# GpSimd scales the exponentials, TensorE turns them plainly, factors are made a pass ahead, and one activation table set serves two stages

**Profile.** The page is one execution under the profiler, slowest core; times in us unless marked ns, Lnnn a source line. Parts: engine busy times, 40 slices in busy tenths (PEclk is TensorE's granted clock), DMA queues, the critical chain, the costliest instruction groups (busy, mean ns, idle before and its releaser), DMA issues.

```text
span 2609.8 us, 33605 instructions
## 1 busy us (share of the span) xinstructions
PE 2502.1 (96%) x12996; PEld 2025.9 (78%) x12996; DVE 1305.4 (50%) x1615; ACT 1067.4 (41%) x1572; POOL 214.2 (8%) x261
## 2 busy tenths in 40 slices
PE   8988899999999989999999999999998999999998
PEld 6855688788878788776688888888867777888887
DVE  4665456577753355426636643244555554433323
ACT  3255423345551255437634332243435553533321
POOL 1101101010000000002101000010012110100000
PEclk9998999999999999999999999999999999999999
DMA  7710254245322223220025632223310011222222
GB/s 243 276 49 1 86 181 174 100 145 193 129 89 105 97 68 97 82 96 1 29 91 206 223 113 99 103 81 98 97 44 16 17 49 41 81 96 96 88 97 81
DMA packets 179141, 264.82 MB, mean 101 GB/s; under 512 B 8304, under 2 KB 127968, under 8 KB 179040
## 3 DMA queue, kind: packets, MB, share of 16 engines
q1 hardware_dynamic: 157584, 194.71, 22.7%
q0 software_dynamic: 15696, 60.30, 6.3%
q10 hardware_dynamic: 5760, 8.38, 0.9%
HBM read 257.08 MB, written 2.10 MB: 99 GB/s over the span
## 4 chain that ended last, share of the span: by engine, by line
PE 82%; DVE 8%; ACT 4%; POOL 2%; issue 2%; DMA 0%; DVEq 0%; ACTq 0%; POOLq 0%
PE ps L707 22%; PE ps L708 22%; PE ps L709 22%; PE ps L1349 3%; PE ps L907 2%; DVE wlo L2267 2%; PE ps L1463 1%; PE ps L985 1%; DVE modulated L2343 1%; PE ps L1438 1%; PE ps L1289 1%; ACT whi L1595 1%; DVE actl L2271 1%; POOL diag L3191 1%; PE ps L749 1%
## 5 line engine op out<-in xcount | busy, mean ns | idle before, releaser
L2267 DVE TENSOR_TENSOR wlo<-raw,whi 128x2048 fp32r<-128x2048 f32 x180 | 412.4, 2291 | 715.3 <-ACT whi L1595 715.3
L707 PE MATMUL ps<-acth,wlo 128*128 128x512 f32 (+1 forms) x1888 | 701.7, 372 | 23.1 <-DVE wlo L2267 13.8
L709 PE MATMUL ps<-acth,whi 128*128 128x512 f32 (+1 forms) x1888 | 695.4, 368 | 0.0
L708 PE MATMUL ps<-actl,whi 128*128 128x512 f32 (+1 forms) x1888 | 695.3, 368 | 0.0
L1595 ACT ACTIVATE whi<-raw 128x2048 fp32r<-128x2048 f32 x180 | 343.8, 1910 | 554.6 <-PE ps L709 553.6
L707 PEld LDWEIGHTS ps<-acth,wlo 128*128 128x128 f32 x1888 | 356.9, 189 | 88.5 <-DVE actl L2271 9.1
L708 PEld LDWEIGHTS ps<-actl,whi 128*128 128x128 f32 x1888 | 357.1, 189 | 59.3 <-issue 1.2
L709 PEld LDWEIGHTS ps<-acth,whi 128*128 128x128 f32 x1888 | 356.8, 189 | 59.4
L707 PE MATMUL ps<-whi,hid_l 128*128 128x512 f32 x528 | 208.1, 394 | 5.2 <-DVE conv_t L2565 3.4
L708 PE MATMUL ps<-wlo,hid_h 128*128 128x512 f32 x528 | 206.7, 391 | 0.0
L709 PE MATMUL ps<-whi,hid_h 128*128 128x512 f32 x528 | 206.4, 391 | 0.0
(11 more groups left out here) (344 smaller groups left out, 3500.7 us busy)
## 6 DMA issues: line engine op xcount, KB each, us to landing
mraw<-in_mod_w POOLq DMA_DIRECT2D x48, 1024.0 KB, 5.6
raw<-in_ffn_w_in SPq DMA_DIRECT2D x44, 1024.0 KB, 4.9
raw<-in_ffn_up SPq DMA_DIRECT2D x22, 1024.0 KB, 4.9
raw<-in_ssm_w_in SPq DMA_DIRECT2D x20, 1024.0 KB, 5.1
raw<-in_ffn_w_out SPq DMA_DIRECT2D x20, 1024.0 KB, 5.0
raw<-in_sb_win SPq DMA_DIRECT2D x12, 1024.0 KB, 5.0
raw<-in_ffn_down SPq DMA_DIRECT2D x10, 1024.0 KB, 5.0
raw<-in_xa_wkv SPq DMA_DIRECT2D x8, 1024.0 KB, 5.2
```

What stands on the lines that cost most here:

```text
L707: nc.tensor.matmul(o, ll, rh, start=start, stop=False, skip_group_check=True)
L708: nc.tensor.matmul(o, lh, rl, start=False, stop=False, skip_group_check=True)
L709: return nc.tensor.matmul(o, lh, rh, start=False, stop=stop, skip_group_check=True)
L2267: nc.vector.tensor_tensor(wlo[:, slot, :], raw[:, slot, :], whi[:, slot, :].bitcast(F32), ALU.subtract) \
```

**Starting point.**

| | us |
|---|---|
| median of 3 (2603.39 to 2610.28) | 2610.04 |
| profiled execution, its own time | 2611.56 |
| span of the profiled execution | 2609.8 |
| TensorE busy in the span | 2502.1 (96%) |
| VectorE busy | 1305.4 (50%) |
| ScalarE busy | 1067.4 (41%) |
| GpSimd busy | 214.2 (8%) |
| last attention, 1964 to 2180 us: TensorE busy | 201.52 of 216.00 |

**Reference program.**

```python
p = masked_softmax(s, causal)              # 16 heads, 4 key groups; two branches: selected, window
o_sel = einsum("bhgqnk,bhqnkd->bqhgd", p, vs)
o = g[..., 0:1] * o_cmp + g[..., 1:2] * o_sel + g[..., 2:3] * o_win
```

```python
log_keep = where(earlier, log_sigmoid(-z), 0.0)
csum = cumsum(log_keep, -1)
w = where(earlier, exp(log_sigmoid(z) + (csum[..., -1:] - csum)), 0.0)
y = rmsnorm(y * silu(z))                   # behind ssd_scan, by groups
```

**Patch.** GpSimd no longer makes `diag`. It multiplies `pn` in place by the factor of each row, strip by strip (widths 128, 256, 384, 512), and TensorE turns the blocks with its transpose against the identity. VectorE makes the factors of pass n+1 in pass n, behind the maxima and ahead of the three low parts, where it made those of pass n at the start of pass n. Ahead of stick-breaking and of the scan, ScalarE loads a table set that holds both Exp and Ln.

```diff
-                        if r == 0:
-                            pe.wait_ge(n_diag, turns(n_diag))
                         if n or r == 2:
                             round_taken(1)
                         for b, (sb, tb) in enumerate(blocks):
                             off = T_STRIPS[tb] + P * sb
-                            last = nc.tensor.matmul(ps[:, 4 + (3 * n + r) % 2, P * b:P * b + P],
-                                                    pn[:, n % 2, off:off + P], diag[:, n % 2, tb, :], start=b == 0,
-                                                    stop=True, skip_group_check=True)
+                            if r == 0:
+                                pe.wait_ge(n_scaled, turns(n_scaled))
+                            last = nc.tensor.transpose(ps[:, 4 + (3 * n + r) % 2, P * b:P * b + P],
+                                                       pn[:, n % 2, off:off + P], ident[:])
                         last.then_inc(n_turned, 1)
...
+            nc.scalar.preload_act_table_set("natural_log_exp_and_others")
             early_exponentials((0, 1))
             early_logarithms((0, 1))
...
+            nc.scalar.preload_act_table_set("natural_log_exp_and_others")
             act.wait_ge(acs_lo, 1)
             act.wait_ge(bc_copied, 8)
...
                 for n in range(2 * QG):
-                    if n:
-                        factors(n, g)
                     if n + 1 < 2 * QG:
                         for tb in T_STRIPS:
                             maximum(n + 1, tb)
+                        factors(n + 1, g)
                     elif not final:
                         for tb in T_STRIPS:
                             maximum(0, tb)
+                        factors(0, g + 1)
                     for r, blocks in enumerate(ROUNDS):
                         dve.wait_ge(n_hi, turns(n_hi))
...
-                    if n + 1 == 2 * QG and not final:
-                        factors(0, g + 1)
...
             for n in range(2 * QG):
                 pool.wait_ge(n_fac, turns(n_fac))
-                nc.gpsimd.tensor_tensor(diag[:, n % 2, :, :], ident[:].unsqueeze(1).to_broadcast([P, TB, P]),
-                                        nst[:, n % 2, 3, :].unsqueeze(2).to_broadcast([P, TB, P]), ALU.mult) \
-                    .then_inc(n_diag, 1)
-                pool.wait_ge(n_diag, turns(n_diag))
+                nc.gpsimd.tensor_tensor(pn[:, n % 2, T_STRIPS[0]:T_STRIPS[0] + P],
+                                        pn[:, n % 2, T_STRIPS[0]:T_STRIPS[0] + P],
+                                        nst[:, n % 2, 3, 0:1].to_broadcast([P, P]), ALU.mult).then_inc(n_scaled, 1)
+                for tb in range(1, TB):
+                    strip = pn[:, n % 2, T_STRIPS[tb]:T_STRIPS[tb] + P * tb + P]
+                    nc.gpsimd.tensor_scalar(strip, strip, nst[:, n % 2, 3, tb:tb + 1], 1.0, ALU.mult, ALU.mult) \
+                        .then_inc(n_scaled, 1)
```

More of the change, by code:

```diff
@@ L339, in build @@
     pc = place("pc", [P, TB, 4 * QG, CMP], at=o)
-    diag = place("diag", [P, 2, TB, P], at=o)
     vb_g = place("vb_g", [P, QG * HD], at=o + 4096); o += 8192
@@ L504, in build @@
     n_fac = sem("n_fac")
-    n_diag = sem("n_diag")
+    n_scaled = sem("n_scaled")
     n_turned = sem("n_turned")
@@ L1358, in nsa_attention @@
             job_scores(0, 0, True)
-            with turns.loop(pe, KV - 1, {q_in[0]: 64, q_in[1]: 64, v_in: 2, n_exps: 32, n_diag: 8, n_lo: 24,
+            with turns.loop(pe, KV - 1, {q_in[0]: 64, q_in[1]: 64, v_in: 2, n_exps: 32, n_scaled: 32, n_lo: 24,
                                          n_taken: 2}) as g:
@@ L3187, in _ @@
         pool.wait_ge(pool_step, turns(pool_step))
-        with turns.loop(pool, KV, {n_taken: 2, v_in: 2, n_diag: 8, n_fac: 8}) as g:
+        with turns.loop(pool, KV, {n_taken: 2, v_in: 2, n_fac: 8}) as g:
             for n in range(2 * QG):
                 pool.wait_ge(n_fac, turns(n_fac))
-                nc.gpsimd.tensor_tensor(diag[:, n % 2, :, :], ident[:].unsqueeze(1).to_broadcast([P, TB, P]),
-                                        nst[:, n % 2, 3, :].unsqueeze(2).to_broadcast([P, TB, P]), ALU.mult) \
-                    .then_inc(n_diag, 1)
-                pool.wait_ge(n_diag, turns(n_diag))
+                nc.gpsimd.tensor_tensor(pn[:, n % 2, T_STRIPS[0]:T_STRIPS[0] + P],
[5 more added lines that the diff above has]
+                        .then_inc(n_scaled, 1)
                 if n == 0:
```

**After the run.** Change in run time: -1.4%.

The kernel after takes 2574.01 us (median of 4, 2573.05 to 2575.01), against 2608.19 us of the kernel before (median of 4, 2603.39 to 2610.28; the first three of these gave the 2610.04 from which the forecast counts): the ratio is 0.9864, with a 95% interval of 0.9848 to 0.988. That is 34.2 us by the medians and 37.0 us by the two profiled spans, 2609.8 and 2572.8. The forecast was 2571 us, in a range of 2556 to 2590.

What follows compares the result with a forecast made beforehand. The prediction took TensorE to set the last attention's pace before and a loop of latencies after. Gains of 26 us there, 11 in stick-breaking and 2 in the scan sum to 39 us: 2571 us, range 2556 to 2590.

Steps and rivals of the forecast that it cites:

- The pace after the change: Last attention: a pass takes 5.35 us after the change, against 6.1 before; 0.8 us for 32 passes, 26 us.
- a loop of latencies: Last attention: scores 0.75, maximum 0.75, exponentials 2.05, high part 0.61, low part 0.69, hand-overs and turning about 0.5; 5.35 us.
- from scores to maxima: Last attention, a term of the 5.35 us pass: the maximum of the scores' first strip, 0.75 us.
- the hand-overs: Last attention, a term of the 5.35 us pass: hand-overs and the turning of round 2, about 0.5 us.
- the exponentials' row: Last attention, a term of the 5.35 us pass: exponentials from 2045.68 to 2047.71, 2.05 us.
- What bound the stage before: Last attention: TensorE sets the pace, busy 201.5 of 216 us; by it alone up to 1.7 us a pass would go.
- GpSimd hides: Last attention: GpSimd's four multiplications, about 2.6 to 3.5 us a pass, fit the 3.6 us left by early factors.
- The way to the other side: Last attention: GpSimd's four multiplications take over 6.1 us a pass, say 7.5, giving 2642 us; slower had chance 0.03.
- The tables, stick-breaking: Stick-breaking: seven 1.283 us loads stand behind the wait for TensorE, as many ahead of the logarithms, partly hidden; 11 us gain.
- The tables, scan: Scan: its eight table loads are mostly off the path; 2 us gain.
- The sum: Whole kernel: gains of the last attention, stick-breaking and scan make 39 us, to 2571 us.

Runs made afterwards that it cites:

- the tables alone: The kernel before with only the two loads of the shared table set added: 2597.84 us, ratio 0.9957.

**Why the forecast of the time was right, and three of its steps were not.**

The kernel took 34.2 us less (2608.19 to 2574.01 us), ratio 0.9864 (0.9848 to 0.988), where 39 us less was forecast, to 2571 us. The main cause is the last attention: 24.9 us of the 37.0 us between the two profiled spans, and 24.3 us by the medians when the attention part of the change was made alone. What it does is shorten the ring of hand-overs that a pass goes round: an ordinary pass, one away from the ends of head pairs and groups, fell from about 6.2 us (5.92 to 6.26) to 5.37 us. Two parts do this, and each alone gives only some of it. With the factors made a pass ahead alone, the stage was 12.8 us shorter; with the scaling on GpSimd and the plain turning alone, 8.1 us; with both, 24.2 us.

**The pace after the change (right).** The forecast built the pace after the change from a loop of latencies: scores, maximum, exponentials, high part, low part, turning of round 2, in sum 5.35 us. The trace of after has 5.37 us from one pass's first exponential to the next's, in 16 of 31 cases. Two terms were off and cancelled: from scores to maxima it takes 1.04 us, not 0.75, since VectorE still works at the last low part; and the hand-overs took less than allowed for. Two runs show that this loop binds. With a third of the output products left out, TensorE's busy time fell by 15.8 us, the stage by only 3.9, and an ordinary pass took 5.36 us, as before that cut. With the low parts of two rounds cut to half, TensorE's work the same, a pass took 5.10 us instead of 5.37, all of the 0.27 us that the cut low part saves. The gain was counted as 0.8 us for 32 passes, 26 us, and was 24.9. That this came so near is in part luck: 6.1 less 5.35 is 0.75, the exponentials' row read as 2.05 us is 2.03, and the loop describes only the ordinary passes, which gained 0.79 us each on average; the others, of which it says nothing, happened to gain 0.62.

**What bound the stage before (wrong).** The forecast said that TensorE sets the pace, because it was busy 201.5 of 216 us. It did not quite: with the factors ahead alone, and the very same 640 products for the turning, an ordinary pass, at 5.92 to 6.26 us before, took 5.63 to 5.88 us, and the stage fell from 213.7 to 200.9. The chain of waits of a stretch of the kernel before, 2040 to 2066 us, has the ring. Each line is start, us, what:

```profile
2044.23 0.39 DVE pnt_l L2271
...
2044.84 0.18 DVE nst L2895
...
2045.09 1.05 POOL diag L3191
2046.14 0.12 issue
2046.26 1.15 PE ps L1349 x8
```

The last low part of a pass, the factors, GpSimd's `diag` and only then the turning of the next pass: that put 2.0 us of hand-over into each pass (2044.23 to 2046.26, half of it GpSimd's 1.05), in which TensorE's scores and products of the pass before just fitted. So its waits were short (6.8 us for GpSimd in all), its busy share was high, and the stage was still 12.8 us longer than the same products took once the factors came early. A busy share of 93% had been read as a bound; it was a near tie, of a ring of about 6.2 us with products of about 5.8. The total came out because it was worked out as the difference of two periods, the measured one before and the counted one after, not from TensorE's busy time.

**GpSimd hides (right).** Its four multiplications of a pass were put at 2.6 to 3.5 us, with 3.6 us of room; they took 0.40 + 0.48 + 0.59 + 0.69 = 2.16 us, and TensorE waited 0.2 us for them in the whole stage. With the factors left at the start of their own pass, the same multiplications cost it 16.0 us of waiting. So moving the factors is what gives GpSimd the room. The way to the other side, that GpSimd's multiplications take 7.5 us a pass and set the period (2642 us), did not come about.

**The tables, stick-breaking (mis-sized: 11 forecast, 4.9 measured).** The forecast took ScalarE's seven table loads of 1.283 us, which stand behind its wait for TensorE and ahead of the attention weights of a head pair, as time on the path, because TensorE is seen to wait for those weights. Row and wait belong to different executions of one line. A load stood ahead of the weights of a pair's first two units, and TensorE went on with the next pair's scores meanwhile; the waits are for the third and fourth, which had no load. The timeline of before, one pair:

```profile
210.06 1.28 ACT L1754 ACT_TABLE_LOAD   x1 [2.35 <-PE ps L985]
...
210.74 1.13 PE L907 MATMUL ps<-q_t,k_t 64*128 64x512 f32 x4
...
217.98 1.06 ACT L1754 ACTIVATE wts<-ps 128x512 f32<-128x512 f32 x2
218.60 0.70 PE L907 MATMUL ps<-q_t,k_t 64*128 64x256 f32 x2 [0.83 <-ACT wts L1754]
```

After the change TensorE still waits 6.7 us for the weights, where it waited 7.4. The stage behind stick-breaking started at 306.7 us instead of 311.6; over all profiled kernels it is 309.8 to 311.7 us with the old loads (four kernels) and 306.1 to 308.4 with the new (four), 3.9 us by the means. Nearly all of that was gained in the first pair: TensorE's first product with the weights came at 183.7 to 185.9 us and at 180.7 to 181.8, some 3.5 us apart by the means (0.7 of it already there at the stage's first exponential), and from there to the end of the stage took 125.7 to 127.7 us and 125.4 to 127.2, which is the same. In the first pair it is the load ahead of the logarithms that shows: VectorE's step behind them began at 167.82 us before and 165.78 after, and before, TensorE waited for it, with a granted clock of 0.50 from 166 to 171 us and 0.66 from 171 to 176:

```profile
171.01 2.08 PE L907 MATMUL ps<-q_t,k_t 64*128 64x512 f32 x4 [0.90 <-DVE sp L2439]
```

The same products after the change began at 169.16 us without such a wait and took 1.28 us. How much of the gain is the wait and how much the clock was not separated.

**The tables, scan (mis-sized: 2 forecast, 5.3 measured).** The forecast took the eight loads of the gated norm behind the scan as mostly off the path. Both kernels enter the scan 4.9 us apart (1162.9 and 1158.0 us). At the first product for the sum of squares they are 8.1 us apart (1190.9 and 1182.8), well before the first logarithm (1216.29), and at the last product of the output projection 10.2 (1369.0 and 1358.8). So only about 2.1 us come from the eight loads between logarithm and exponential, as forecast, and 3.2 us from the scan's start, which the forecast overlooked. The 2.1 holds in all eight profiled kernels: 178.0 to 178.1 us between these two products with the old loads, 176.0 with the new. There the change moves one load ahead of a wait. ScalarE and TensorE before, and ScalarE after:

```profile
1163.94 1.28 ACT L2027 ACT_TABLE_LOAD   x1
1165.23 5.13 ACT L2027 ACTIVATE decay<-ps,neg_acs 128x512 f32<-128x512 f32 x12
...
1167.07 0.98 PE L1438 MATMUL ps<-acs_t,pick 128*128 128x512 f32 x4 [1.96 <-ACT decay L2027]
```

```profile
1156.77 1.28 ACT L2051 ACT_TABLE_LOAD   x1
1158.06 1.37 ACT L2015 ACTIVATE cbm<-ps 128x512 f32<-128x512 f32 x3
```

The load stood between TensorE's arguments and the first decay, and TensorE waited 1.96 us; after, the load ran earlier, and that wait is 0.54 us, though the wait just ahead of it rose from 0.66 to 1.13 us. So the larger part of the 3.2 us goes with TensorE's clock: the granted clock fell to 0.77 and then 0.54 of full speed in the 10 us from there before, and stayed at 1.00 after. The first group of products with the decays, from their start to that of the next arguments, took 5.08 us before (1170.66 to 1175.74) and 3.17 after (1164.45 to 1167.62). In the kernel with only the factors made ahead, which has the same load and the same wait of 1.96 us but got its clock back sooner, it took 3.22. The Trainium skill, page "ScalarE: Activation LUTs", section "Table sets: the hidden batching unit", says that natural_log_exp_and_others holds both ln and exp, so that going from one to the other needs no second load; by that rule the loads between them go, and in the trace they do (ScalarE ran 1572 instructions before and 1546 after, the 26 fewer being table loads: 18 in stick-breaking and 8 in the scan). Some 1.7 us of the 11.9 by which the last attention starts earlier lie behind the scan, where nothing was changed; their cause was not looked for, and from the scan's end to the last attention the kernels with the old loads alone differ by 3.0 us (593.9 to 596.9).

**The sum.** The tables were put at 13 us and gave 11 us alone. One of their terms was some 6 us too high and the other 3 us too low, and that these cancelled in part is luck.

**What to carry to other kernels.**

A high busy share does not show what sets the pace of a pipelined loop. Add up the ring of hand-overs from one pass's landmark to the next's, compare it with the engine's work, and if they are near each other, expect that both have to be cut before the full gain shows. Where a helper has work with slack, such as a scaling on GpSimd, the order of the engine that feeds it (factors behind the maxima, ahead of the low parts) decides whether the slack is there. And a wait that the profile puts down to a line belongs to some of its executions: look in the timeline whether the instruction that you take away stands ahead of those.

**What the runs showed of the hardware.**

A wait of 2 us cost TensorE more than itself, by its clock. Stretches at the start of the scan, before and after (stretch, length, busy time of TensorE, weight loads, VectorE, ScalarE, GpSimd, then the granted clock, DMA share, GB/s):

```profile
1165.00:1170.00 5.00, 2.79 (x13) 2.09 (x11) 2.77 (x2) 4.99 (x13) 0.00 (x0) 0.77 0.62 210
1170.00:1175.00 5.00, 5.00 (x26) 2.42 (x27) 3.20 (x3) 2.14 (x6) 0.00 (x0) 0.54 0.00 0
```

```profile
1160.00:1165.00 5.00, 3.44 (x24) 2.33 (x25) 3.50 (x3) 5.00 (x13) 0.00 (x0) 1.00 0.60 210
1165.00:1170.00 5.00, 5.00 (x48) 3.66 (x46) 3.16 (x3) 2.34 (x7) 1.62 (x2) 1.00 0.00 0
```

Before, TensorE was busy 2.79 of 5 us, and the granted clock fell to 0.77 and then 0.54, close to its lower level of 1.2 GHz; four products of the decays (the first of them with 512 columns) took 1.97 us there and 1.08 us at a granted clock of 1.00, the level of 2.4 GHz. After, with 3.44 us busy, it stayed at 1.00. In the two other profiled kernels with the old tables and GpSimd scaling the clock in these stretches fell to 0.74 and 0.58, in the one with the factors ahead alone to 0.66; in the three others with the new load (the tables alone among them) it stayed at 1.00.

A table load on ScalarE took 1283 ns, and from the end of the instruction ahead of it to the start of the one behind it was about 1.3 us (the load starts at 1163.94, the decays at 1165.23). The Trainium skill, page "ScalarE: Activation LUTs", section "What ACT_TABLE_LOAD costs", has about 1283 ns for the load, with which the trace agrees, and a drain of about 1380 ns beside it, 2.66 us in sum; the measured 1.3 us decides here.

The multiplication on GpSimd was cheaper as a tensor with a scalar per row than as a product of two tensors: 692 ns for 512 columns (22.1 us for 32) against 1042 ns for the same width in `diag`, whose operands are both repeated by the access pattern, and a median of 1049 ns in another product of two tensors of this width, `xdt` of the scan. Whether the repeated operands cost anything was not tested.
